# Input projection of a hybrid decoder step: split, rounded three-pass matmuls replaced by plain 32-bit ones with a ring of three weight chunks

### What does this kernel compute?

```python
xn = rmsnorm(x, norm_mix)
z = xn @ w_in                      # (tokens, 1024) @ (1024, 6416), float32
gq, gk, gv, gg, glr, sq, sk, sv, gate_a, gate_b = jnp.split(z, splits, axis=-1)
log_a = log_sigmoid(glr @ gla_w_decay + gla_b_decay) / GLA_TAU
o_a = rmsnorm(gla_chunked(gq, gk, gv, log_a), gla_norm) * silu(gg)
o_b = sliding_window_attention_with_sinks(sq, sk, sv)
h = x + (sigmoid(gate_a) * (o_a @ w_branch_a) + sigmoid(gate_b) * (o_b @ w_branch_b)) @ w_out
# PEER: per token 8 heads x top 16 of 16384 experts; gathers rows of u and of v (1024 floats each)
h = h + peer_ffn(rmsnorm(h, norm_ffn), peer_w_q, peer_keys1, peer_keys2, peer_u, peer_v)
```

### What was edited?

The halves, their buffers, semaphores and streams are gone. The turned rows are kept once as 32-bit `xT`, a product is one plain 32-bit matmul per step, read straight from the loaded chunk, and the chunks have a ring of three buffers instead of two.

```diff
-SPLITS = 4
+W_RING = 3
@@ project_room
-                r.xh = sb(tag + "xh", [P, KT, n], F32R)
-                r.xl = sb(tag + "xl", [P, KT, n], F32R)
+                r.xT = sb(tag + "xT", [P, KT, n])
...
-                r.wh = sb(tag + "wh", [P, KT * SMALL], F32R)
-                r.w, r.wl = [], []
-                for part in range(2):
-                    with nc.sbuf_tensor(f"{tag}w{part}", [P, KT * SMALL], F32) as raw:
-                        r.w.append(raw)
-                    r.wl.append(sb(f"{tag}wl{part}", [P, KT * SMALL], F32R))
+                r.w = sb(tag + "w", [P, W_RING, KT * SMALL])
@@ project_weights
-                yield g.at(0.5) if c < 2 else g.at(g.item_x[g.chunk_item[c - 1] - 1] + 4.5)
+                yield g.at(0.5) if c < W_RING else g.at(g.item_x[g.chunk_item[c - W_RING + 1] - 1] + 4.5)
                 q = CHUNKS * g.index + c
-                if c < 2 and g.index:
+                if c < W_RING and g.index:
                     after_feed(sp, g.index)
-                if c >= 2:
-                    sp.wait_ge(m_done, g.last_item(c - 2) + 1)
+                if c >= W_RING:
+                    sp.wait_ge(m_done, g.last_item(c - W_RING) + 1)
...
@@ project_turn_act
-                    act.activation(r.xh[:, 4 * c:4 * c + 4, i * P:(i + 1) * P], t_ps[c], ACT.Copy).then_inc(xh_ready, 1)
+                    act.activation(r.xT[:, 4 * c:4 * c + 4, i * P:(i + 1) * P], t_ps[c], ACT.Copy).then_inc(xT_ready, 1)
@@ project_high (ScalarE), project_low_rows and project_low (VectorE): all removed
-                    act.activation(quarter(r.wh, c, part), quarter(r.w[q % 2], c, part), ACT.Copy).then_inc(wh_ready, 1)
...
-                    dve.tensor_tensor(r.xl[:, 4 * c:4 * c + 4, cols], t_ps[c], r.xh[:, 4 * c:4 * c + 4, cols].bitcast(F32),
-                                      ALU.subtract).then_inc(xl_ready, 1)
...
-                    dve.tensor_tensor(quarter(r.wl[q % 2], c, part), quarter(r.w[q % 2], c, part),
-                                      quarter(r.wh, c, part).bitcast(F32), ALU.subtract).then_inc(wl_ready, 1)
@@ project_products
+                if n == g.chunk_item[c]:
+                    pe.wait_ge(w_in[q % W_RING], 16 * (q // W_RING + 1))
                 wait(pe, staged, item - 2)
                 out = ps_of(g)[item % 3][:, 0:width]
                 for k in range(KT):
-                    if first and k % 2 == 0:
-                        pe.wait_ge(wl_ready, SPLITS * q + k // 2 + 1)
-                    pe.matmul(out, lhs[0][:, k, :], rhs[0][:, k, :], start=(k == 0), stop=False)
-                    pe.matmul(out, lhs[0][:, k, :], rhs[1][:, k, :], start=False, stop=False)
-                    last = pe.matmul(out, lhs[1][:, k, :], rhs[0][:, k, :], start=False, stop=(k == KT - 1))
-                    if k == KT - 1:
-                        last.then_inc(m_done, 1)
-                    elif last_of_chunk and k % 2:
-                        last.then_inc(part_used, 1)
+                    last = pe.matmul(out, lhs[:, k, :], rhs[:, k, :], start=(k == 0), stop=(k == KT - 1))
+                last.then_inc(m_done, 1)
```

More of the change, by code:

```diff
@@ L23 @@
 F32 = mybir.dt.float32
-F32R = mybir.dt.float32r
 U32 = mybir.dt.uint32
@@ L389, in layer_stage @@
         j_turned = sem("j_turned")
[L390 to L395, removed]
+        xT_ready = sem("j_xT_ready")
+        w_in = [sem(f"j_w{s}") for s in range(W_RING)]
         m_done = sem("j_m_done")
@@ L654, in ps_of, with chunk_view @@
             return early_ps if g.index == 0 else late_ps
-        def chunk_view(buffer, c):
+        def chunk_view(g, r, c):
             width = SMALL if c == 0 else WIDTH
-            return buffer[:, 0:KT * width].rearrange("p (k n) -> p k n", k=KT)
-        def quarter(buffer, c, part):
-            return chunk_view(buffer, c)[:, 2 * part:2 * part + 2, :]
+            return r.w[:, (CHUNKS * g.index + c) % W_RING, 0:KT * width].rearrange("p (k n) -> p k n", k=KT)
         def x_at(g, i):
@@ L681, in project_weights @@
             for c in range(CHUNKS):
-                yield g.at(0.5) if c < 2 else g.at(g.item_x[g.chunk_item[c - 1] - 1] + 4.5)
+                yield g.at(0.5) if c < W_RING else g.at(g.item_x[g.chunk_item[c - W_RING + 1] - 1] + 4.5)
                 q = CHUNKS * g.index + c
-                if c < 2 and g.index:
+                if c < W_RING and g.index:
                     after_feed(sp, g.index)
-                if c >= 2:
-                    sp.wait_ge(m_done, g.last_item(c - 2) + 1)
+                if c >= W_RING:
+                    sp.wait_ge(m_done, g.last_item(c - W_RING) + 1)
                 if c == 0:
-                    sp.dma_start(r.w[q % 2][:, :], i_("w_small").rearrange("p k n -> p (k n)")).then_inc(w_in[q % 2], 16)
+                    sp.dma_start(r.w[:, q % W_RING, :], i_("w_small").rearrange("p k n -> p (k n)")).then_inc(w_in[q % W_RING], 16)
                 else:
-                    sp.dma_start(r.w[q % 2][:, 0:KT * WIDTH], i_("w_big")[c - 1]).then_inc(w_in[q % 2], 16)
+                    sp.dma_start(r.w[:, q % W_RING, 0:KT * WIDTH], i_("w_big")[c - 1]).then_inc(w_in[q % W_RING], 16)
         def project_out(sp, g, r):
@@ L908, in project_turn @@
                 for c in range(2):
-                    wait(pe, xl_ready, 2 * (n - 1) + c + 1)
+                    wait(pe, xT_ready, 2 * (n - 1) + c + 1)
                     for j in range(4):
@@ L915, in project_products, with product @@
         def project_products(pe, g, r):
-            def product(n, c, width, lhs, rhs, first, last_of_chunk):
+            def product(n, c, width, lhs, rhs):
                 item, q = g.item0 + n, CHUNKS * g.index + c
+                if n == g.chunk_item[c]:
+                    pe.wait_ge(w_in[q % W_RING], 16 * (q // W_RING + 1))
                 wait(pe, staged, item - 2)
@@ L922, in product @@
                 for k in range(KT):
-                    if first and k % 2 == 0:
-                        pe.wait_ge(wl_ready, SPLITS * q + k // 2 + 1)
-                    pe.matmul(out, lhs[0][:, k, :], rhs[0][:, k, :], start=(k == 0), stop=False)
-                    pe.matmul(out, lhs[0][:, k, :], rhs[1][:, k, :], start=False, stop=False)
-                    last = pe.matmul(out, lhs[1][:, k, :], rhs[0][:, k, :], start=False, stop=(k == KT - 1))
-                    if k == KT - 1:
-                        last.then_inc(m_done, 1)
-                    elif last_of_chunk and k % 2:
-                        last.then_inc(part_used, 1)
+                    last = pe.matmul(out, lhs[:, k, :], rhs[:, k, :], start=(k == 0), stop=(k == KT - 1))
+                last.then_inc(m_done, 1)
             def rows(start, width):
-                return [half[:, :, start:start + width] for half in (r.xh, r.xl)]
+                return r.xT[:, :, start:start + width]
             def weights(c, start, width):
-                q = CHUNKS * g.index + c
-                return [chunk_view(half, c)[:, :, start:start + width] for half in (r.wh, r.wl[q % 2])]
+                return chunk_view(g, r, c)[:, :, start:start + width]
             n = 0
@@ L942, in project_products @@
                 yield g.at(g.item_x[n])
-                pe.wait_ge(xl_ready, 2 * (g.tiles0 + i + 1))
-                product(n, 0, 2 * KV, rows(i * P, P), weights(0, RANK, 2 * KV), i == 0, False)
+                pe.wait_ge(xT_ready, 2 * (g.tiles0 + i + 1))
+                product(n, 0, 2 * KV, rows(i * P, P), weights(0, RANK, 2 * KV))
                 n += 1
@@ L947, in project_products @@
                 yield g.at(g.item_x[n])
-                product(n, 0, BLOCK, weights(0, RANK, KV), rows(b * BLOCK, BLOCK), False, False)
+                product(n, 0, BLOCK, weights(0, RANK, KV), rows(b * BLOCK, BLOCK))
                 n += 1
@@ L951, in project_products @@
                 yield g.at(g.item_x[n])
-                product(n, 0, BLOCK, weights(0, 0, P), rows(b * BLOCK, BLOCK), False, b == g.blocks - 1)
+                product(n, 0, BLOCK, weights(0, 0, P), rows(b * BLOCK, BLOCK))
                 n += 1
@@ L957, in project_products @@
                         yield g.at(g.item_x[n])
-                        product(n, c, WIDTH, rows(i * P, P), weights(c, 0, WIDTH), i == 0, i == g.count - 1)
+                        product(n, c, WIDTH, rows(i * P, P), weights(c, 0, WIDTH))
                         n += 1
@@ L963, in project_products @@
                             yield g.at(g.item_x[n])
-                            product(n, c, BLOCK, weights(c, half * P, P), rows(b * BLOCK, BLOCK),
-                                    half == 0 and b == 0, half == 1 and b == g.blocks - 1)
+                            product(n, c, BLOCK, weights(c, half * P, P), rows(b * BLOCK, BLOCK))
                             n += 1
@@ L972, in project_decay @@
                 pe.wait_ge(j_consts, 48 * (g.index + 1))
-                pe.wait_ge(xl_ready, 2 * (g.tiles0 + g.count))
+                pe.wait_ge(xT_ready, 2 * (g.tiles0 + g.count))
```

(9 more changed lines are left out.)

### What did one profiled run look like?

How to read it: one execution, slowest core, us unless ns; L and a number is a source line. 1 busy time by engine, 2 the same in 40 slices (tenths; PEclk the granted TensorE clock), 3 DMA queues, 4 the chain that set the end, 5 groups by cost and what they waited for, 6 DMA issues and landing times.

```text
span 3924.3 us, 40038 instructions
## 1 busy us (share of the span) xinstructions
PE 3008.3 (77%) x14004; PEld 1670.0 (43%) x14004; DVE 2342.9 (60%) x5917; ACT 831.9 (21%) x1969; POOL 2214.5 (56%) x2188
## 2 busy tenths in 40 slices
PE   7998778599777798789967768688966665666667
PEld 7987567478533345467743323235510000001111
DVE  3333788566587554577657757456466666666540
ACT  5474401243245201133224301000100000000000
POOL 0000455555466655566556757566777777776775
PEclk9999789799877899899987867798977777777999
DMA  3535799899999999999999999999999999999999
GB/s 139 182 131 199 238 366 410 318 395 411 398 383 363 394 409 391 340 400 411 412 382 375 404 349 395 384 409 412 412 402 409 409 409 407 408 402 377 409 410 350
DMA packets 434609, 1433.14 MB, mean 365 GB/s; under 512 B 50664, under 2 KB 119848, under 8 KB 414040
## 3 DMA queue, kind: packets, MB, share of 16 engines
q0 software_dynamic: 313344, 1140.99, 74.1%
q1 hardware_dynamic: 121064, 289.60, 20.0%
HBM read 1375.43 MB, written 56.16 MB: 365 GB/s over the span
## 4 chain that ended last, share of the span: by engine, by line
PE 34%; DMA 31%; POOL 14%; DVE 8%; issue 7%; ACT 4%; SPq 2%; ACTq 0%; POOLq 0%; DVEq 0%; PEldq 0%
DMA e_v_rows<-in_v,e_expT 21%; PE e_o_ps L2343 7%; POOL e_v_rows L2033 7%; POOL e_u_rows L2023 6%; PE X L1900 5%; DVE e_u_rows L2259 4%; PE X L1865 3%; DMA jb_w<-in_w_big 2%; PE X L925 2%; DMA e_u_rows<-in_u,e_expert 1%; PE X L927 1%; PE X L926 1%; PE X L1882 1%; DMA n_st<-in_state 1%; DVE jb_wl L879 1%
## 5 line engine op out<-in xcount | busy, mean ns | idle before, releaser
L2023 POOL DMA_INDIRECT e_u_rows<-in_u,e_expert x1024 | 1067.6, 1043 | 1013.4 <-DVE e_expert L2176 394.8
L2343 PE MATMUL e_o_ps<-e_v_rows,e_zw 128*32 128x512 f32 x4352 | 1194.6, 747 | 521.6 <-DMA e_v_rows<-in_v,e_expT 508.4
L2033 POOL DMA_INDIRECT e_v_rows<-in_v,e_expT x1088 | 1082.8, 995 | 659.5 <-PE e_o_ps L2343 381.7
L2259 DVE CUSTOM_DVE_ANT_0 e_u_rows<-e_u_rows,X 128x1024 f32<-128x1024 f32 x674 | 818.5, 1215 | 386.5 <-DMA e_u_rows<-in_u,e_expert 256.9
L2343 PEld LDWEIGHTS e_o_ps<-e_v_rows,e_zw 128*32 128x32 f32 x4352 | 200.7, 123 | 1392.9 <-DMA e_v_rows<-in_v,e_expT 1065.4
L2259 DVE CUSTOM_DVE_ANT_0 e_u_rows<-e_u_rows,e_xn 128x1024 f32<-128x1024 f32 x414 | 502.4, 1217 | 138.0 <-DMA e_u_rows<-in_u,e_expert 137.6
L1865 PE MATMUL X<-m_hold,f_ring 128*128 128x384 f32 (+1 forms) x768 | 234.2, 462 | 39.6 <-DMA f_ring<-in_w_feed 33.1
L879 DVE TENSOR_TENSOR jb_wl<-jb_w,jb_wh 128x512 fp32r<-128x512 f32 (+1 forms) x200 | 132.3, 689 | 175.0 <-ACT jb_wh L795 171.1
L1900 PE MATMUL X<-m_hold,f_ring 128*128 128x384 f32 (+1 forms) x768 | 231.3, 455 | 0.7 <-issue 0.7
L925 PE MATMUL X<-jb_xh,jb_wh 128*128 128x384 f32 x544 | 191.1, 351 | 16.4 <-DVE jb_wl L879 16.0
L1865 PEld LDWEIGHTS X<-m_hold,f_ring 128*128 128x128 f32 x768 | 146.1, 194 | 130.7 <-DMA f_ring<-in_w_feed 33.5
(11 more groups left out here) (314 smaller groups left out, 4299.3 us busy)
## 6 DMA issues: line engine op xcount, KB each, us to landing
f_ring<-in_w_feed SPq DMA_DIRECT2D x60, 1024.0 KB, 8.5
jb_w<-in_w_big SPq DMA_DIRECT2D x48, 1024.0 KB, 8.2
ja_w<-in_w_big SPq DMA_DIRECT2D x24, 1024.0 KB, 5.0
a_ring<-in_w_feed SPq DMA_DIRECT2D x20, 1024.0 KB, 6.0
e_v_rows<-in_v,e_expT POOLq DMA_INDIRECT x1088, 10.4
e_u_rows<-in_u,e_expert POOLq DMA_INDIRECT x1024, 10.8
z_feat<-jb_stage SPq DMA_DIRECT2D x64, 192.0 KB, 7.1
e_sc<-scores SPq DMA_DIRECT2D x35, 256.0 KB, 6.5
```

The lines of the kernel that those rows point to most:

```text
L2023: pool.indirect_dma_start(u_ring[:, count % U_RING, :], None, u_dram, bass.IndirectOffsetOnAxis(ap=index, axis=0)).then_inc(u_got[count % ...
L2033: pool.indirect_dma_start(v_ring[:, count % V_RING, :], None, v_dram, bass.IndirectOffsetOnAxis(ap=expT[:, t % 2, n:n + 1], axis=0)).then_ ...
L2259: dve.tensor_tensor_reduce(u_ring[:, count % U_RING, :], u_ring[:, count % U_RING, :], rows, 1.0, 0.0, ALU.mult, ALU.add, dots[:, t % 2, h ...
L2343: last = pe.matmul(o_ps[32 * j:32 * (j + 1), cols], zw[:, part % 2, j, hot_col:hot_col + 32], v_ring[:, (first + j) % V_RING, cols], start ...
```

### How fast was the old version?

| what | us or share |
|---|---|
| median of 3 runs | 3925.44 us (3922.82 to 3931.14) |
| the profiled execution's span | 3924.3 us |
| PE busy (matmul) | 3008.3 us, 77% |
| PEld busy (weight load) | 1670.0 us, 43% |
| VectorE (DVE) busy | 2342.9 us, 60% |
| ScalarE (ACT) busy | 831.9 us, 21% |
| GpSimd (POOL) busy | 2214.5 us, 56% |
| subtraction `jb_wl`, `ja_wl` on VectorE | 132.3 + 67.4 us |
| rounding `jb_wh` on ScalarE | 120.5 us |
| HBM traffic, mean | 365 GB/s |

### What was predicted before the run?

TensorE was taken to bound the three projection stretches: 177 us more products, less 10, 20 and 15 us of idle time, leaves 132 us; less 20 us for gathers, 112 us, so 4037 us, range 3985 to 4085.

### Did it help?

Slower: a run takes 1.5% more time than it did.

The kernel after the change takes 3979.89 us (median of 4 runs, 3976.53 to 3986.26) against 3924.13 us before: a ratio of 1.0148, 95% interval 1.0134 to 1.0161 (the two medians alone give 1.0142). The profiled execution's span is 3978.2 us.

The account below looks back on a forecast made before the run.

Parts of the forecast that it names:

- Fewer matmuls are not less work: In the projection stretches, one plain product leaves two records, each slower than a rounded pass, so TensorE work grows.
- The price of an item: An item grows by 0.71 us at 256 columns and 1.17 at 384: 59 us a stretch, 177 us in all.
- What idle time gives back: Half of TensorE's idle 19, 40 and 30 us in the three stretches is won back: 10, 20 and 15 us.
- 20 us more for gathers that set the pace: Where gathers were the limit, some added TensorE work may be absorbed: 20 us off, leaving 112 us.
- The third stretch: Third projection stretch: charged 44 us; a slower TensorE slows the gathers there, at a DMA share of 1.02.
- its case for the other side: All 89 us of idle time go, gathers hide added products in the last two stretches: near 3900 us; chance of faster 0.05.
- Delays are not made up later: The first stretch's delay moves everything through the first feed; stretches behind the other two have no free DMA time to catch up.
- The removed split work: In the projection stretches, part of TensorE's idle time is waits for split weights, counted within the half won back.

### Why was the prediction right in direction and wrong in size?

**The main cause.** The kernel became slower by 56 us (ratio 1.0148) because a plain 32-bit matmul costs TensorE more than the three rounded passes that it replaces, and TensorE sets the pace of the first projection stretch and, in the main, of the second (each of the three spans of tiles has one). Started back to back, an item (one output tile, eight steps) took 2.88 us in rounded passes and 3.45 us plain at 256 columns, 4.24 and 5.16 us at 384. With everything else of the change kept and only the matmuls set back to three rounded passes, without the split work, the kernel took 3889.88 us: the plain matmuls cost 90 us, and what else was changed gave 32 us back (the kernel before took 3922.36 us on that run's chip).

**Fewer matmuls are not less work: right.** The prediction said that one plain product leaves two records, each slower than a rounded one, and that the sum is dearer. The trace shows 16 records for an item where there were 24, with starts 0.32 us apart at 384 columns (5.16 / 16) where rounded ones are 0.18 us apart (4.24 / 24). The Trainium skill, in "FP8 and Floating Point Precision", section "TensorE Precision Notes", says that true FP32 makes four passes through the array. By that, as an estimate that counts a rounded matmul as one pass, four against three passes would make an item 1.33 times as long; the trace has 1.22 (5.16 / 4.24) and 1.20 (3.45 / 2.88), so the direction agrees and the measured factor is lower.

**The price of an item: over-sized.** The prediction put the growth at 0.71 and 1.17 us for an item, 59 us in a stretch and 177 us in all. It compared two different readings: for the rounded passes the distance of starts, for the plain ones the length of a merged row, which ends with the tail of its last record. By starts on both sides the growth is 0.57 and 0.92 us, 46.7 us in a stretch and 140 us in all. The first stretch bears this out: without the split work TensorE was full there with either matmul, and it took 248.0 us with rounded passes and 295.2 us with plain ones, 47.2 us apart. This step made 37 us of the error.

**What idle time gives back: under-sized.** The prediction counted 45 us of idle time as won back (10, 20 and 15 us in the three stretches), and 20 us more for gathers that set the pace. Measured, 46.7 us of products were added to each, and the stretches grew by 24.9, 24.1 and -0.6 us: 22, 23 and 47 us were absorbed, 92 us instead of 65. In the first stretch TensorE had 19 us without work before and none after (busy 294.84 of 295.20 us), so that all of it went and not half. In the second stretch the 20 us came close by luck: they are half of 40 us of idle time, of which 28.4 us were waits for normed rows ahead of the first product, and these the change leaves. The waits of TensorE for those rows, before and after (total us, times, longest):

```profile
PE X L912 <- DVE jb_late L860: 28.4, 2, 20.0
PE X L860 <- DVE jb_late L827: 30.9, 2, 19.3
```

What the products filled there was 17 of the 21 us without work behind the first product (busy 276.11 of 297.20 us before, 317.08 of 321.30 us after); what the other 6 us are is not shown.

**The third stretch: the step that failed.** The prediction charged it 44 us, as if TensorE set its pace; the 20 us that it took off for gathers are less than half of that, and the hiding of the products under gathers stood in its case for the other side. In fact gathers of expert rows set that pace. The stretch took 327.3 us at 408 GB/s before and 326.7 us at 411 GB/s after; with the rounded matmuls put back and the split work left out it still took 322.8 us at 411 GB/s. When plain matmuls were used in that stretch alone, the kernel took 3889.72 us against 3889.88 us without them. TensorE's waits for gathered v rows fell from 25.5 to 1.9 us there, and the matmuls that sum these rows were busy 47 us instead of 67, at a granted clock of 1.00 instead of 0.96: the dearer products took the place of both. They fill the room almost to its end (TensorE is busy for 324 of 327 us after the change), so that they fit is luck as far as the prediction goes. A sign was there before the change: a DMA share of 1.02 beside 17.9 us of waits of TensorE for v rows, against 6.0 us in the second stretch. In the forecast's own terms, 49, 39 and 44 us for the stretches, less 20 us, came out as 25, 24 and -1 us, and 5.5 us came in outside the stretches.

**Delays are not made up later: right.** The first stretch's 25 us come back as the first gather's start (397.7 and 423.1 us), and the third stretch starts 54 us later than before; the spans end 54 us apart.

**The removed split work: real, but worth little beside plain matmuls.** The prediction took it that waits for the split weights would be won back. They were, but the slower products would have hidden most of them anyway: with nothing changed in the kernel before but its matmuls these waits fell from 37.4 to 11.2 us over the three stretches, and it took 3990.05 us, 10 us above the full change and just at the edge of the noise, while the same removal is worth 32 us beside rounded passes. The third weight buffer, which the prediction named beside it, gave nothing that can be measured: with two buffers the changed kernel took 3973.44 us (ratio to before 1.0138, against 1.0148 with three).

### What carries over to other kernels?

Price a matmul by the distance of starts in a row of like records, on both sides of a comparison; the duration of a record or of a merged row holds a tail that overlaps the next one. Then ask of each stretch by itself which engine or queue sets its pace, and charge added work only where that engine does: here, without the split work, the same 47 us of added products made the three stretches longer by 47, 32 and 4 us. Work taken from helper engines pays only as far as the busiest engine waited for it, and a slower engine there hides such waits by itself.

### What was not expected of the hardware?

A 32-bit product of 384 columns took 0.65 us (two records, 5.16 us / 8) and its three rounded passes 0.53 us (4.24 us / 8), so that splitting by hand took 18% less of TensorE's time. TensorE filled 99 to 100% of all three stretches with plain matmuls at a granted clock of 0.99 to 1.00. Where products filled TensorE's waits, other matmuls became faster as well: in the third stretch the granted clock rose from 0.96 to 1.00, and the matmuls that sum the v rows were busy 20 us less.
